# A hybrid attention layer on eight cores: square sums on TensorE, halo keys turned together, lows moved to GpSimd, a new order of the opening and of the heads

## What was changed

- The sum of squares over k-slices of the first piece is half made by VectorE and half by TensorE (four products with ones that accumulate), that of the second piece wholly by TensorE; the others stay on VectorE. The two halves of the square_sums tile are no longer used in turn.
- The low of piece 2 (tile 3) is made by GpSimd instead of VectorE (LO_FIRST). GpSimd and the others also share the weight panels' highs and lows differently (POOL_HI, POOL_LO): among others the low of value panel 1 goes to VectorE, the highs of key panels 1 and 2 to ScalarE, and the high of value panel 3 to GpSimd.
- GpSimd clears the unused halves of q at the very start; the staging of value panel 3 moves out of q's place for that.
- In the windowed attention the two blocks' halo probabilities (64 keys each) lie side by side in a row and are turned together: three turns of 128 columns for a head instead of four, and 384 columns instead of 512 to copy. The values of the halo tile lie twice, each with its other half zero, so PV keeps its four units.
- The register loads of the offsets move from TensorE's start to behind its second projection, and their transfer behind x, w and data.
- OPENING, ORDER and LOADS are new.

```diff
+DVE_SUMS = [KT // 2, 0] + [KT] * 9
-LO_FIRST = 3
+LO_FIRST = 2
-L_A, L_B = NFOX, NFOX + 2 * P + 1
-L_W = NFOX + 2 * (2 * P + 1)
+L_A, L_B = NFOX, NFOX + 1 + 3 * DH
+L_W = NFOX + 2 * (3 * DH + 1)
 OPENING = [
-    ("split", ("v", 1)), ("hi", 0), ("part_lo", ("v", 1)), ("lo", 0), ("sq", 1, 0), ("sum", 1, 0),
-    ("split", ("v", 2)), ("part_lo", ("v", 2)), ("split", ("v", 3)), ("part_lo", ("v", 3)), ("ss", 1),
-    ("job_hi", ("v", 0, 0)), ("root", 1), ("norm", 1), ("job", ("v", 0, 0)), ("split", ("k", 0)),
-    ("part_lo", ("k", 0)), ("evac", ("v", 0, 0)), ("hi", 1), ("lo", 1), ("split", ("k", 1)), ("part_lo", ("k", 1)),
-    ("job", ("v", 0, 1)), ("sq", 2, 0), ("take", ("v", 0, 0)), ("sq", 3, 0), ("sum", 2, 0), ("take", ("v", 0, 1)),
...
+    ("hi", 0), ("split", ("v", 1)), ("part_lo", ("v", 1)), ("lo", 0), ("sq", 1, 0), ("split", ("v", 2)),
+    ("part_lo", ("v", 2)), ("split", ("v", 3)), ("part_lo", ("v", 3)), ("ss", 1), ("job_hi", ("v", 0, 0)),
+    ("root", 1), ("norm", 1), ("job", ("v", 0, 0)), ("hi", 1), ("take", ("v", 0, 0)), ("lo", 1),
+    ("part_lo", ("k", 0)), ("sq", 2, 0), ("evac", ("v", 0, 0)), ("split", ("k", 1)), ("split", ("k", 0)),
+    ("split", ("k", 2)), ("part_lo", ("k", 1)), ("job", ("v", 0, 1)), ("offsets", 0), ("sq", 3, 0), ("sum", 2, 0),
...
 LOADS = [
-    ("x", 0), ("w", 0), ("w", 3), ("data",), ("w", 1), ("x", 1), ("w", 2), ("x", 2), ("w", 4), ("w", 5), ("w", 6),
-    ("x", 3), ("w", 7), ("x", 4), ("shapes",), ("w", 8), ("w", 10), ("w", 9),
+    ("x", 0), ("w", 0), ("data",), ("offsets",), ("w", 1), ("x", 1), ("w", 6), ("w", 2), ("w", 3), ("w", 4),
+    ("x", 2), ("w", 5), ("x", 3), ("w", 10), ("w", 7), ("shapes",), ("x", 4), ("w", 9), ("w", 8),
 ]
 POOL_LO = [
-    ("gate", 0, 1), ("gate", 1, 0), ("gate", 1, 2), ("k", 1), ("k", 2), ("k", 3), ("q", 0, 0), ("q", 1, 0),
-    ("q", 1, 3), ("v", 0), ("v", 1), ("v", 3), ("va",),
+    ("gate", 0, 0), ("gate", 1, 2), ("k", 1), ("k", 2), ("k", 3), ("ka",), ("q", 0, 0), ("q", 1, 0), ("q", 1, 3),
+    ("v", 0), ("v", 3), ("va",),
 ]
 POOL_HI = [
-    ("gate", 0, 1), ("k", 1), ("k", 2),
+    ("gate", 0, 1), ("ka",), ("q", 1, 0), ("q", 1, 1), ("va",), ("q", 1, 2), ("gate", 1, 1), ("v", 3),
 ]
...
+        def va_places(t):
+
+            return ((slice(0, P), t),) if t < 2 else ((slice(0, DH), 2), (slice(DH, P), 3))
...
-        L_TURN = (L_A + 1, L_A + 1 + P, L_B, L_B + P)
-        SWA_UNITS = ((0, 0), (0, 2), (1, 2), (1, 1))
+        L_TURN = (L_A + 1, L_A + 1 + P, L_A + 1 + 2 * P)
+        SWA_UNITS = ((0, 0, 0), (0, 2, 1), (1, 3, 1), (1, 1, 2))
...
-                    n = P * len(GROUPS[g]) if g < SWA else 4 * P
+                    n = P * len(GROUPS[g]) if g < SWA else 3 * P
...
-            pe.wait_ge(offsets_loaded, 16)
-            off = [pe.value_load(offs[0:1, i:i + 1], min_val=0, max_val=P) for i in range(len(SETS))]
+            off = []
+            def load_offsets(to):
+                pe.wait_ge(offsets_loaded, 16)
+                for i in range(len(SETS)):
+                    to.append(pe.value_load(offs[0:1, i:i + 1], min_val=0, max_val=P))
...
                 if st[0] == "ss":
                     p = st[1]
-                    pe.wait_ge(sq_summed, tiles_before(p + 1))
                     if p >= 2:
                         pe.wait_ge(normed_h, KT * (p - 1))
-                    pe.matmul(factor_bank(p)[:, 0:piece_width(p)], ones[:, :], ssq[:, s_columns(p)], start=True, stop=True
-                              ).then_inc(summed, 1)
+                    w, by_dve = piece_width(p), DVE_SUMS[p]
+                    if by_dve < KT:
+                        pe.wait_ge(squared, tiles_before(p + 1))
+                    for i in range(len(PIECES[p])):
+                        for k in range(by_dve, KT):
+                            ins = pe.matmul(factor_bank(p)[:, i * P:(i + 1) * P].rearrange("p (a n) -> p a n", a=2), ones[:, :],
+                                            squares_of(p, i)[:, :, k, :], start=k == by_dve, stop=k == KT - 1 and not by_dve)
+                    if by_dve:
+                        pe.wait_ge(sq_summed, sum(len(PIECES[q]) for q in range(p + 1) if DVE_SUMS[q]))
+                        ins = pe.matmul(factor_bank(p)[:, 0:w], ones[:, :], ssq[:, 0:w], start=by_dve == KT, stop=True)
+                    ins.then_inc(summed, 1)
+                elif st[0] == "offsets":
+                    load_offsets(off)
```

More of the change, by code:

```diff
@@ L140 @@
 ORDER = [
[L141 to L150, removed]
+    ("evac", 2, 1), ("pt", 2, 1), ("exp", 2, 3), ("pt", 2, 2), ("y_lo", 5, 0), ("pt_lo", 2, 0), ("bias", 1, 2),
+    ("evac", 2, 2), ("exp", 2, 4), ("exp", 2, 5), ("pt", 2, 3), ("pt", 2, 4), ("split", 2, 1), ("bias", 1, 3),
+    ("pt_lo", 2, 1), ("PV", 3, 5), ("S", 1, 4), ("S", 1, 5), ("PV", 2, 0), ("job", 2, 2), ("T", 2, 3),
+    ("bias", 1, 4), ("bias", 1, 5), ("pt_lo", 2, 2), ("gated", 2, 1), ("max", 1, 0), ("part_lo", 2, 1),
+    ("gated", 2, 2), ("evac", 2, 3), ("exp", 1, 0), ("split", 2, 2), ("job", 2, 3), ("S", 0, 0), ("job", 1, 0),
+    ("PV", 2, 1), ("T", 2, 4), ("split", 2, 3), ("exp", 1, 1), ("part_lo", 2, 2), ("part_lo", 2, 3), ("pt_lo", 2, 3),
+    ("y_sum", 3, 0), ("pt_lo", 2, 4), ("bias", 0, 0), ("gated", 2, 3), ("split", 1, 0), ("pt", 2, 5), ("evac", 1, 0),
+    ("exp", 1, 2), ("pt", 1, 0), ("S", 0, 1), ("PV", 2, 2), ("YT", 4, 0), ("T", 2, 5), ("PV", 2, 3), ("PV", 2, 4),
+    ("T", 1, 0), ("y", 4, 0), ("S", 0, 2), ("y_hi", 4, 0), ("bias", 0, 1), ("pt_lo", 2, 5), ("job", 1, 1),
+    ("S", 0, 3), ("part_lo", 1, 0), ("gated", 1, 0), ("T", 1, 1), ("T", 1, 2),
 ]
@@ L175 @@
[L175 to L179, removed]
[11 rows of a table removed]
@@ L191 @@
[L191 to L195, removed]
@@ L196 @@
-    ("twice", ("q", 0, 1)), ("split", ("ka",)), ("evac", ("q", 0, 1)), ("take", ("q", 0, 1)), ("sum", 9, 0),
[4 rows of a table removed]
[L201 to L204, removed]
@@ L205 @@
-    ("twice", ("q", 0, 3)), ("lo", 9), ("job", ("v", 13, 1)), ("evac", ("v", 13, 1)), ("take", ("q", 0, 3)),
-    ("ss", 10), ("root", 10), ("job", ("k", 3, 0)), ("norm", 10), ("take", ("v", 13, 1)), ("take", ("k", 3, 0)),
-    ("job", ("k", 3, 1)), ("evac", ("k", 3, 0)), ("hi", 10), ("split", ("gate", 1, 0)), ("lo", 10),
-    ("evac", ("k", 3, 1)), ("evac", ("k", 3, 2)), ("evac", ("v", 15, 0)), ("evac", ("v", 14, 0)),
-    ("take", ("k", 3, 1)), ("take", ("k", 3, 2)), ("part_lo", ("gate", 1, 0)), ("job", ("k", 3, 2)),
[6 rows of a table removed]
@@ L216 @@
-    ("take", ("k", 4, 2)), ("take", ("k", 4, 3)), ("band",), ("job", ("ka",)), ("evac", ("k", 4, 3)),
-    ("evac", ("ka",)), ("take", ("ka",)), ("split", ("gate", 0, 0)), ("take", ("va", 0)),
-    ("part_lo", ("gate", 0, 0)), ("job", ("va", 0)), ("evac", ("va", 0)), ("job", ("va", 1)), ("evac", ("va", 1)),
-    ("take", ("va", 1)), ("job", ("va", 2)), ("evac", ("va", 2)), ("take", ("va", 2)), ("split", ("gate", 1, 1)),
-    ("part_lo", ("gate", 1, 1)), ("job", ("gate", 1, 0)), ("evac", ("gate", 1, 0)), ("split", ("gate", 0, 1)),
@@ L221 @@
-    ("part_lo", ("gate", 0, 1)), ("job", ("gate", 0, 0)), ("evac", ("gate", 0, 0)), ("gated", ("gate", 1, 0)),
-    ("gated", ("gate", 0, 0)), ("split", ("gate", 1, 2)), ("part_lo", ("gate", 1, 2)),
[4 rows of a table added]
+    ("split", ("k", 2)), ("part_lo", ("k", 1)), ("job", ("v", 0, 1)), ("offsets", 0), ("sq", 3, 0), ("sum", 2, 0),
+    ("take", ("v", 0, 1)), ("sum", 3, 0), ("job", ("v", 1, 0)), ("evac", ("v", 0, 1)), ("evac", ("v", 1, 0)),
+    ("root", 2), ("prepare",), ("part_lo", ("k", 2)), ("split", ("k", 3)), ("ss", 2), ("evac", ("k", 0, 0)),
@@ new lines @@
+    ("norm", 2), ("take", ("v", 1, 0)), ("job", ("k", 0, 0)), ("hi", 2), ("take", ("k", 0, 0)), ("ss", 3),
+    ("job", ("v", 1, 1)), ("root", 3), ("evac", ("v", 1, 1)), ("sq", 4, 0), ("evac", ("k", 0, 2)), ("norm", 3),
+    ("take", ("v", 1, 1)), ("lo", 2), ("part_lo", ("k", 3)), ("lo", 3), ("hi", 3), ("sum", 4, 0), ("sum", 4, 1),
+    ("sq", 4, 1), ("take", ("k", 0, 2)), ("job", ("k", 0, 2)), ("job", ("k", 0, 1)), ("evac", ("k", 0, 1)), ("eb",),
+    ("take", ("k", 0, 1)), ("split", ("q", 1, 0)), ("part_lo", ("q", 1, 0)), ("root", 4), ("norm", 4),
[6 rows of a table added]
@@ new lines @@
+    ("evac", ("v", 3, 1)), ("evac", ("v", 4, 0)), ("root", 5), ("part_lo", ("q", 1, 3)), ("norm", 5),
[3 rows of a table added]
+    ("split", ("q", 0, 0)), ("sq", 6, 0), ("sum", 6, 0), ("sum", 6, 1), ("take", ("k", 1, 1)), ("job", ("k", 1, 0)),
+    ("evac", ("k", 1, 1)), ("sq", 6, 1), ("evac", ("v", 5, 0)), ("evac", ("q", 1, 2)), ("take", ("v", 5, 0)),
+    ("take", ("q", 1, 2)), ("job", ("k", 1, 1)), ("job", ("v", 5, 0)), ("norm", 6), ("job", ("q", 1, 2)), ("ss", 6),
+    ("root", 6), ("evac", ("k", 1, 2)), ("evac", ("v", 5, 1)), ("evac", ("k", 1, 3)), ("take", ("k", 1, 2)),
[3 rows of a table added]
@@ new lines @@
+    ("take", ("k", 1, 3)), ("take", ("v", 7, 0)), ("sum", 7, 1), ("take", ("v", 6, 0)), ("take", ("v", 6, 1)),
[5 rows of a table added]
```

(82 more changed lines are left out.)

17 lines of the change are left out of this document (3 added, 14 removed), and 60 rows, old and new, of the table OPENING.

## The program it belongs to

```python
h = rms_norm(x, g_pre)                       # x / sqrt(mean(x*x) + eps) * g
z = jnp.einsum('bsd,dp->bsp', h, w_in) + b_in
qa, ka, va, ga, qf, kf, vf, gf, fz, ma, mb = split_columns(z)
ya = swa_sink_attention(qa, ka, va, sinks, rel_bias)   # window: own chunk of 64 and the one before, plus a sink
log_f = jax.nn.log_sigmoid(fz)
yb = forgetting_attention(qf, kf, vf, log_f)           # full causal, 2048 keys, logits + c_t - c_s
ya = ya * jax.nn.silu(ga)
yb = yb * jax.nn.silu(gf)
merged = (jax.nn.sigmoid(ma) * jnp.einsum('bsw,wd->bsd', ya, w_br_a)
          + jax.nn.sigmoid(mb) * jnp.einsum('bsw,wd->bsd', yb, w_br_b))
out = x + rms_norm(jnp.einsum('bsd,de->bse', merged, w_out), g_post)
```

## The kernel as it stood

| | before |
|---|---|
| median of 3 runs | 407.2 us (406.62 to 407.21) |
| the profiled execution: its time | 407.4 us |
| span of its slowest core | 405.6 us |
| spans of the eight cores | 399.8 to 405.6 us |
| TensorE (PE) busy | 368.8 us, 91% |
| VectorE (DVE) busy | 293.4 us, 72% |
| ScalarE (ACT) busy | 204.1 us, 50% |
| GpSimd (POOL) busy | 116.4 us, 29% |

### Profiler output for the unedited kernel

How to read it: one execution, slowest core, us unless ns; L and a number is a source line. 1 busy time by engine, 2 the same in 40 slices (tenths; PEclk the granted TensorE clock), 3 DMA queues, 4 the chain that set the end, 5 groups by cost and what they waited for, 6 DMA issues and landing times.

```text
span 405.6 us, 8479 instructions; the slowest of 8 cores (399.8 to 405.6 us)
## 1 busy us (share of the span) xinstructions
PE 368.8 (91%) x3307; PEld 285.9 (70%) x3307; DVE 293.4 (72%) x649; ACT 204.1 (50%) x370; POOL 116.4 (29%) x112
## 2 busy tenths in 40 slices
PE   0079897999999999999999998999999999899994
PEld 0057776846688457885586886898888988786661
DVE  1798968865679365675216487988989897777775
ACT  3543617363644336343316454566657767454633
...
DMA packets 16049, 52.28 MB, mean 129 GB/s; under 512 B 1770, under 2 KB 3466, under 8 KB 16010
## 3 DMA queue, kind: packets, MB, share of 16 engines
...
HBM read 50.45 MB, written 1.28 MB: 128 GB/s over the span
## 4 chain that ended last, share of the span: by engine, by line
PE 77%; DVE 10%; DMA 4%; issue 3%; POOL 2%; ACT 2%; SPq 1%; DVEq 0%; POOLq 0%
PE bank L1469 37%; PE bank L1462 16%; PE bank L1442 5%; PE bank L1554 4%; PE bank L1569 4%; PE bank L1505 3%; DMA w_stage<-w_v 3%; DMA rel<-rel 2%; DVE square_sums L1222 1%; DVE x_stage L1238 1%; POOL wk L951 1%; DVE h_own L1247 1%; PE bank L1533 1%; PE bank L1534 1%; PE bank L1535 1%
## 5 line engine op out<-in xcount | busy, mean ns | idle before, releaser
L1469 PE MATMUL bank<-h_own,w_ring 128*128 128x256 f16 (+1 forms) x792 | 93.0, 274 | 0.0
L1469 PEld LDWEIGHTS bank<-h_own,w_ring 128*128 128x128 f16 x792 | 76.6, 98 | 10.8
L1462 PE MATMUL bank<-wv,h_chunks 128*128 128x260 f16 x672 | 76.9, 274 | 1.3 <-issue 1.3
L1469 PE MATMUL bank<-h_chunks,wk 128*128 128x512 f16 (+1 forms) x384 | 74.2, 352 | 0.0
L1462 PEld LDWEIGHTS bank<-wv,h_chunks 128*128 128x128 f16 x672 | 65.7, 98 | 11.4 <-issue 1.6
L1469 PEld LDWEIGHTS bank<-h_chunks,wk 128*128 128x128 f16 x384 | 37.5, 98 | 33.7
L1227 DVE SCALAR_TENSOR_TENSOR w_ring<-w_stage,w_ring 128x1024 f16<-128x1024 f32 x35 | 45.8, 1308 | 11.1 <-ACT w_ring L1069 11.0
L941 POOL TENSOR_SCALAR w_ring<-w_stage 128x1024 f16<-128x1024 f32 x20 | 21.9, 1095 | 79.2 <-PE bank L1469 76.0
L1167 DVE SCALAR_TENSOR_TENSOR keys<-bank,bias,keys 64x512 f16<-64x512 f32 (+1 forms) x40 | 25.7, 643 | 25.6 <-ACT keys L1004 25.0
L1004 ACT ACTIVATE keys<-bank,bias 64x512 f16<-64x512 f32 (+1 forms) x40 | 23.8, 596 | 33.6 <-PE bank L1469 33.3
L1116 ACT ACTIVATE probs_t<-bank 128x512 f16<-128x512 f32 (+1 forms) x48 | 25.9, 541 | 24.8 <-PE bank L1554 24.8
...
## 6 DMA issues: line engine op xcount, KB each, us to landing
...
```

The lines of the kernel that those rows point to most:

```text
L1462: ins = pe.matmul(dst[:, 0:2 * VP], h_of(c, a)[:, k, t * P:(t + 1) * P], wv16[:, b, k, 2 * g * VP:2 * (g + 1) * VP], **flags)
L1469: ins = pe.matmul(dst[:, 0:n_cols], w[a][:, k, :], h_of(c, b)[:, k, 0:n_cols], **flags)
```

## A guess before measuring

Bound where the change first acts by the chain making the first normalised tiles, not TensorE. Opening 3.5 - 0.5, turns 0.9, head order 0.5 sum to 4.4 us: from 407.2 to 402.8 us, range 399.0 to 406.6.

## Timing with the edit

Faster: a run takes 2.6% less time than it did.

| | before | after |
|---|---|---|
| median | 407.29 us (6 runs beside it) | 396.85 us (6 runs) |
| ratio, with its 95% interval | | 0.9739 (0.9722 to 0.9755) |
| profiled execution, its time | 407.4 us | 396.5 us |
| span of its slowest core | 405.6 us (core 6) | 394.7 us (core 7) |
| first scores issued, median core / latest core | 236.2 / 239.3 us | 228.5 / 229.6 us |

The account below looks back on a forecast made before the run.

Parts of the forecast that it names:

- The path: Whole kernel: TensorE is nearly saturated from about 80 us on, so each microsecond the opening delivers earlier should reach the end.
- The opening is worth 3.5 us, minus 0.5 us: Opening: 3.5 us gained by earlier first tiles, constants and lighter GpSimd; 0.5 us back for late offsets and VectorE.
- The first projection was to start 1 us earlier: Opening: VectorE's sum before TensorE's first projection goes, TensorE adds instead; the projection starts about 1 us earlier.
- the estimate of 3.2 us: Opening: TensorE adds eight k-slices at its slow pace in 3.2 us, begun near 17 us.
- The low of tile 1: Opening: sooner factors and this low ahead of the first key panel take most of the 2.42 us wait away.
- VectorE's 18.08 of 20 us: Opening: VectorE works that much and also makes the second value panel's low; with late offsets, 0.5 us lost.
- The turns of the heads: Heads: one turn of four disappears, 0.11 us each, 0.9 us gained for eight heads.
- the new order of the steps: Heads: the new order of the head steps counted as 0.5 us gained, without a row for it.
- the copies: Heads: the shorter copies of ScalarE and VectorE lie off the path; no gain counted.
- The way to be slower: After 40 us: VectorE and GpSimd deliver panels and lows later, TensorE waits on a slow clock; about 410 us, slower 0.14.

## Review

### Why the prediction was wrong

The main cause of the measured 10.4 us is the new order of the opening, with its new share of weight panels between the engines. With the old order and the old share put back into the changed kernel it took 404.0 us instead of 396.9 us, and the first scores (the first product of keys and q, the end of the opening) came 6.6 us later in the median core. About half of the 6.6 us is a collision of GpSimd with VectorE, the other half are waits of TensorE between 42 and 71 us that the new order fills with other jobs.

1. *The path.* The prediction said that TensorE is nearly saturated from 80 us on and that what the opening gains reaches the end. Right: in the kernel before the first scores came between 233.5 and 239.3 us, and each core was done 166.3 to 166.7 us after its own. In the slowest core they came 11.0 us earlier after the change (239.3 to 228.3 us), and its span is 10.9 us shorter (405.6 to 394.7 us).

2. *The opening is worth 3.5 us, minus 0.5 us.* This is the term that failed: 7.7 us in the median core, 9.7 us in the latest. It was priced up to the first job of tile 1 only. In the median core that job ended 3.8 us earlier, near the 3.5 us of the sum; the other 3.9 us lie behind it, in waits that the sum put at nothing. In the slowest cores, whose rows the prediction used, it was too small there as well: 6.8 us up to the end of that job (35.3 to 28.6 us), and 4.2 us behind. The parts:
   - The first projection was to start 1 us earlier; it started 0.9 us earlier in the median core (19.2 to 18.3 us), and 3.4 us earlier in the slowest (21.62 to 18.18 us). Eight k-slices took TensorE 3.51 us, near the estimate of 3.2 us, but that was luck: the estimate comes to one record of 0.40 us for a slice, and the trace has two records for a slice, 16 of 0.22 us each. In the slowest core they began at 14.83 us and not at 17 us, because the constants (the first reciprocal starts at 9.05 us, was 10.88 us) and the first highs (done at 12.9 us, was 16.0 us) were ready sooner. Yet this matters little for the end: with both sums back on VectorE the first projection started at 19.69 us in one core and its 24 matmuls took 4.98 us, and the median core's first scores were only 1.1 us later.
   - The low of tile 1. The prediction saw TensorE's wait of 2.42 us for it, and the slow pace after it, and put its cure down to sooner factors and to the order of VectorE's steps. The main cause was GpSimd: with the old order the two halves took 4.05 us beside GpSimd's work on key panels 1 and 2, and 1.29 us in the one core where GpSimd was the one held up; that core sent its first scores 3.4 us before the median one. With the old order kept and only the highs of those two panels moved to ScalarE, the two halves took 1.28 or 1.29 us in every core and TensorE's wait fell to 0.2 us or less. With the low moved ahead of a panel's as well, the kernel took 400.4 us and its first scores came at 231.8 us instead of 235.1 us.
   - The low of tile 0. The trace of the kernel before held the sign here: VectorE took 3.62 us for two halves that need 1.28 us alone (the line below). The two cores in which it took 3.6 to 3.7 us started their first projection at 20.4 and 21.6 us, the other six at 18.3 to 19.5 us. The prediction read VectorE's 18.08 of 20 us as work that fills it and took 0.5 us off for that; a part of it was VectorE held up and counted as busy: two panels' lows took 2.44 and 2.34 us there and the low of tile 1 took 2.12 us, where they need 1.24, 1.24 and 1.28 us alone. The Trainium skill, page "SBUF — State Buffer", section "Who interferes with whom", says that a VectorE instruction with two SBUF inputs contends with a GpSimd instruction that reads SBUF. By that rule the trace agrees: the subtraction took 4.05 us beside GpSimd and 1.28 us alone, and the sum over one input took 1.90 us beside GpSimd at 19 us and 1.87 us with GpSimd idle at 6.5 us.
   - The later waits. In the slowest core before, TensorE waited 1.7 us for lows of key panels, 1.34 us before a job of chunk 1 and 1.62 us for a sum at 71 us; the last two are in all eight cores. The prediction counted none of them. The new order puts one key job and one query job behind the first jobs of chunk 1. With the key job alone back in its old place the kernel took 399.2 us where the changed one took 396.6 us on the same chip, and TensorE waited 1.20 us and 1.36 us again.

```profile
15.54 3.62 DVE L1247 TENSOR_TENSOR h_own<-x_stage,h_own 128x512 f16<-128x512 f32 x2 [1.51 <-ACT h_own L1075]
```

3. *The turns of the heads: 0.9 us, and 0.5 us for the new order of the steps.* Heads and tail gained 2.2 us in the median core (166.4 to 164.2 us). With a fourth turn and its longer copies put back they took 164.7 us in the two cores whose clock stayed up and whose other waits were unchanged, 0.6 to 0.8 us more than the fastest cores of the changed kernel, turn and copies together: the 0.9 us for the turns was about right. The median rose by 2.0 us, since in four of the eight cores the granted clock fell behind a wait for VectorE's copy that had grown from 0.72 to 0.97 us. So the copies, which the prediction held to be off the path, are on it at that place; that the longer wait brought the clock down is likely but not shown, as another core had the same wait and kept its clock. What is left of the 2.2 us, about 1.4 us, is likely the new order of the steps and whatever else changed in the heads; the prediction had 0.5 us for it without a row, and no run separates it. The slowest core of the profiled run had none of this gain (166.4 us as before): it waited 2.07 us ahead of scores for which six cores waited 1.1 us, and its next 24 matmuls took 4.45 us instead of 2.78 us.

```profile
242.36 0.61 PE L1513 MATMUL bank<-keys,q 128*128 128x256 f16 x4 [2.07 <-DVE peak L1307]
242.82 4.45 PE L1477 MATMUL bank<-h_own,w_ring 128*128 128x256 f16 x24
```

4. *The way to be slower*, that VectorE and GpSimd deliver later after 40 us, did not come: TensorE is full from 40 us on. The mechanism named in it is real, seen from the other engine (VectorE was slowed beside GpSimd), and the new lists take it away rather than add to it.

What stays open: how the 3.3 us that the later order is worth divide between the two moved jobs and the order of the loads, and what decides which of VectorE and GpSimd is held up when they meet. And the slow matmuls can't be priced exactly: they differ from core to core with the same wait.
